# Gated-delta heads one after the other in offset streams, with the recurrent-unit half of the output product between their half levels

## The diff under test

The heads go one after the other, unrolled. Head h does its levels in banks 0 to 2 or 4 to 6; between its half levels stand the output steps of head h-1 and, from level 5 on, the input steps of head h+1. Banks 3 and 7 hold sums of the output product: behind every half level TensorE does one `out_part`, three matmuls of the product's recurrent-unit half (128 parts in all, 96 in the levels, the rest behind the last head and in the norm). VectorE adds each finished sum to the residual (`out_add`, 16 times). The slots of `w_out` are reordered, recurrent-unit rows first, so that slots 2 to 7 are split inside the head stage; the output product behind the norm keeps the delta heads' half, with an evacuation each slot. The staging copy of q, k and v goes; the scaling of v and the copy of beta go from VectorE to ScalarE. The spread of the norm's factor uses six banks and then two.

```diff
--- before.py
+++ after.py
@@ sync_program @@
+    def out_w(i):
+        load(S_OUT, i, 0, wov[:, 8 - 8 * (i // 8):16 - 8 * (i // 8), 256 * (i % 8):256 * (i % 8) + 256])
     for i in range(4):
...
+    old_state(0)
+    old_state(1)
+    out_w(4)
+    out_w(5)
+    ready = {0: (6,), 2: (7,), 3: (8,), 4: (9,), 6: (10,)}
+    for h in range(HG):
+        for i in ready.get(h, ()):
+            out_w(i)
+        new_states(h)
+        if h + 2 < HG:
+            sp.wait_ge(m.o_s2[h % 2], 16 * (h // 2 + 1))
+            sp.wait_ge(m.o_s8[h % 2], 16 * (h // 2 + 1))
+            old_state(h + 2)
+    for i in range(11, 16):
+        out_w(i)
...
@@ tensor_program @@
-    with pe.Fori(0, HG // 2) as t:
-        heads(t)
+    def keys_rows(h):
+        b, g, q, k, v = head(h)
+        pe.wait_ge(m.head_end, h + 1)
+        for d, y in ((0, k), (1, v)):
+            for c0, n, c in TOK:
+                tr(ps[0:n, b + d, 128 * c:128 * c + 128], y[:, c0:c0 + n], 128)
+        pe.wait_ge(m.g_row, h + 1)
+        mm(ps[:, b + 2, 0:NT], m.ones[0:8, :], g.rows[0:8, 1, :], True, True)
+        mm(ps[:, b, 384:512], m.ones[0:8, :], g.rows[0:8, 0, 0:128], True, True)
+        mm(ps[:, b + 1, 384:512], m.ones[0:8, :], g.rows[0:8, 0, 128:256], True, True)
+        mm(ps[:, b + 2, NT:NT + NS], m.ones[0:8, :], g.rows[0:8, 0, SEQ:NT], True, True).then_inc(m.g_bb, 1)
+    def grams(h):
+        b, g, q, k, v = head(h)
+        pe.wait_ge(m.g_eb, h + 1)
+        for d, y in ((2, k), (1, q)):
+            for c0, n, c in TOK:
+                last = mm(ps[0:n, b + d, c0:c0 + n], k[:, c0:c0 + n], y[:, c0:c0 + n], True, True)
+        last.then_inc(m.g_gram, 1)
...
+    def samples_old(h):
+        b, g, q, k, v = head(h)
+        pe.wait_ge(m.s8_full[h % 2], 16 * (h // 2 + 1))
+        for s in range(BS):
+            last = mm(ps[:, b + 1, 288 + 8 * s:296 + 8 * s], g.S8[:, s, :],
+                      g.kq[:, s, :, :].rearrange("p a t -> p (a t)"), True, True)
+        last.then_inc(m.g_xs, 1)
...
+    def samples_new(h):
+        b, g, q, k, v = head(h)
+        pe.wait_ge(m.g_vm, h + 1)
+        for d in range(2):
+            last = mm(ps[:, b + 2 - 2 * d, :], g.kd[0:NS, 2, :],
+                      g.Vm[0:NS, 4 * d:4 * d + 4, :].rearrange("p b v -> p (b v)"), True, True)
+        last.then_inc(m.g_ds, 1)
+    def out_part(i):
+        unit, k = i // 8, i % 8
+        slot, n = unit // 2, unit % 2
+        if k == 0:
+            pe.wait_ge(m.split_done, S_OUT + slot + 1)
+            if unit >= 2:
+                pe.wait_ge(m.out_ev, unit - 1)
+        wh, wl = slot_parts(S_OUT, slot, 8)
+        last = products(ps[:, 3 + 4 * n, 0:NT], wh[:, k, 128 * n:128 * n + 128], wl[:, k, 128 * n:128 * n + 128],
+                        m.Bh[:, 8 + k, :], m.Bl[:, 8 + k, :], k == 0, k == 7)
+        if k == 7:
+            last.then_inc(m.slot_used if n else m.out_mm, 1)
+    def levels(h):
+        g = 12 * h
+        level_q(h, 1)
+        out_part(g)
+        if h > 0:
+            value0(h - 1)
+        level_t(h, 1)
+        if h > 0:
+            samples_old(h - 1)
+        out_part(g + 1)
+        level_q(h, 2)
+        if h > 0:
+            state1(h - 1)
+        out_part(g + 2)
+        level_t(h, 2)
+        if h > 0:
+            cross1(h - 1)
+        out_part(g + 3)
+        level_q(h, 3)
+        out_part(g + 4)
+        if h > 0:
+            value1(h - 1)
+        level_t(h, 3)
+        out_part(g + 5)
+        if h > 0:
+            state2(h - 1)
+        level_q(h, 4)
+        out_part(g + 6)
+        if h > 0:
+            samples_new(h - 1)
+        level_t(h, 4)
+        out_part(g + 7)
+        level_q(h, 5)
+        out_part(g + 8)
+        if h + 1 < HG:
+            keys_rows(h + 1)
+        level_t(h, 5)
+        out_part(g + 9)
+        if h + 1 < HG:
+            grams(h + 1)
+        level_q(h, 6)
+        out_part(g + 10)
+        level_t(h, 6)
+        out_part(g + 11)
+        if h + 1 < HG:
+            first_t(h + 1)
+    keys_rows(0)
+    grams(0)
+    first_t(0)
+    pe.wait_ge(m.mixl_done, 1)
+    for h in range(HG):
+        levels(h)
+    value0(HG - 1)
+    for i in range(96, 100):
+        out_part(i)
+    samples_old(HG - 1)
+    for i in range(100, 102):
+        out_part(i)
...
+    samples_new(HG - 1)
+    for i in range(114, 120):
+        out_part(i)
...
+    for i in range(120, 128):
+        out_part(i)
     pe.wait_ge(m.on_ref, BASE["on_ref"] + 1)
-    for h in range(HG):
-        last = to_all(m.rs8[0:8, :], h, h)
+    for h in range(6):
+        last = to_all(m.rs8[0:8, :], h, h + h // 3)
+    last.then_inc(m.on_mm, 1)
+    pe.wait_ge(m.on_half, BASE["on_half"] + 1)
+    for h in range(6, 8):
+        last = to_all(m.rs8[0:8, :], h, h - 6)
     last.then_inc(m.on_mm, 1)
     pe.wait_ge(m.og_done, BASE["og_done"] + 1)
     pe.wait_ge(m.mixl_done, 2)
-    with pe.Fori(0, 4) as t:
-        k16(S_OUT, t, *B, None, 0)
+    for j in range(8):
+        wh, wl = slot_parts(S_OUT, j, 8)
+        pe.wait_ge(m.split_done, S_OUT + j + 9)
+        for k in range(8):
+            for n in range(2):
+                last = products(ps[:, 2 * (j % 4) + n, 0:NT], wh[:, k, 128 * n:128 * n + 128],
+                                wl[:, k, 128 * n:128 * n + 128], m.Bh[:, k, :], m.Bl[:, k, :], k == 0, k == 7)
+        last.then_inc(m.slot_used, 1)
...
@@ scalar_program @@
+    def head_in(h):
+        b, g = 4 * (h % 2), m.g[h % 2]
+        act.wait_ge(m.g_row, h + 1)
+        act.wait_ge(m.g_bb, h + 1)
+        for d, y, q in ((0, g.kd, 6), (1, g.vb, 0)):
             for c, n in ((0, 128), (1, 128), (2, NS)):
-                last = A(g.kd[0:n, c, :], ps[0:n, b, 128 * c:128 * c + 128], ACT.Copy,
-                         scale=g.sc1[0:n, 6 + c:7 + c])
-            last.then_inc(m.g_kd, 1)
-        for x, b, g in both:
-            act.wait_ge(m.g_diff, 2 * t + (x + 1))
-            A(g.Eb[:], ps[:, b + 2, 0:NT], ACT.Exp).then_inc(m.g_eb, 1)
-            A(g.dec[:, 0:SEQ], g.dec[:, 0:SEQ], ACT.Exp)
-            A(g.dec[0:NS, SEQ:NT], g.dec[0:NS, SEQ:NT], ACT.Exp).then_inc(m.g_dec, 1)
-        for x, b, g in both:
-            act.wait_ge(m.g_v0, 2 * t + (x + 1))
-            A(g.vn[:, 0, :], ps[:, b, 0:128], ACT.Copy).then_inc(m.g_vn0, 1)
-        for x, b, g in both:
-            act.wait_ge(m.g_xs, 2 * t + (x + 1))
-            old = ps[:, b + 3, 64:128].rearrange("p (b a t) -> p b a t", b=BS, a=2)
-            A(g.XT[:].rearrange("p (b t) -> p b t", b=BS), old[:, :, 0, :], ACT.Copy).then_inc(m.g_xt, 1)
-            A(g.oS[:].rearrange("p (b t) -> p b t", b=BS), old[:, :, 1, :], ACT.Copy)
-        for x, b, g in both:
-            act.wait_ge(m.g_s1, 2 * t + (x + 1))
-            A(g.S1[:], ps[:, b, 128:256], ACT.Copy).then_inc(m.g_s1c, 1)
-        for x, b, g in both:
-            act.wait_ge(m.g_v1, 2 * t + (x + 1))
-            A(g.vn[:, 1, :], ps[:, b + 2, 128:256], ACT.Copy).then_inc(m.g_vn1, 1)
-            act.wait_ge(m.g_vs, 2 * t + (x + 1))
-            A(g.vn[0:NS, 2, :], ps[0:NS, b + 3, 384:512], ACT.Copy).then_inc(m.g_vns, 1)
-    with act.Fori(0, HG // 2) as t:
-        heads(t)
-
-
+                last = A(y[0:n, c, :], ps[0:n, b + d, 128 * c:128 * c + 128], ACT.Copy,
+                         scale=g.sc1[0:n, q + c:q + c + 1])
+        last.then_inc(m.g_kd, 1)
+        A(g.BB[:, 0:SEQ].rearrange("p (c n) -> p c n", c=2), ps[:, b:b + 2, 384:512], ACT.Copy)
+        act.wait_ge(m.g_diff, h + 1)
+        A(g.BB[:, SEQ:NT], ps[:, b + 2, NT:NT + NS], ACT.Copy)
+        A(g.Eb[:], ps[:, b + 2, 0:NT], ACT.Exp).then_inc(m.g_eb, 1)
+        A(g.dec[:, 0:SEQ], g.dec[:, 0:SEQ], ACT.Exp)
+        A(g.dec[0:NS, SEQ:NT], g.dec[0:NS, SEQ:NT], ACT.Exp).then_inc(m.g_dec, 1)
...
+    head_in(0)
+    levels(0)
+    levels(1)
+    split(S_OUT, 2, 0)
+    levels(2)
+    split(S_OUT, 3, 0)
+    levels(3)
+    levels(4)
+    split(S_OUT, 4, 0)
...
@@ vector_program @@
...
+    def samples_new(h):
+        b, g, _ = head(h)
+        dve.wait_ge(m.g_ds, h + 1)
+        s8 = g.S8[:].rearrange("p b v -> p (b v)")
+        TT(s8[:, 0:512], s8[:, 0:512], ps[:, b + 2, :], ADD)
+        TT(s8[:, 512:1024], s8[:, 512:1024], ps[:, b, :], ADD).then_inc(m.s8_done, 1)
+        dve.wait_ge(m.s8_done, h + 1)
+        V.tensor_copy(g.sc1[:, 0:1], m.scal[:, 0, 0:1]).then_inc(m.head_end, 1)
+    def out_add(unit):
+        if unit % 2:
+            dve.wait_ge(m.slot_used, S_OUT + unit // 2 + 1)
+        else:
+            dve.wait_ge(m.out_mm, unit // 2 + 1)
+        x = m.hT[:, unit, :]
+        TT(x, x, ps[:, 3 + 4 * (unit % 2), 0:NT], ADD).then_inc(m.out_ev, 1)
+    def out_step(i):
+        if i % 8 == 7:
+            out_add(i // 8)
+    def levels(h):
+        g = 12 * h
+        level_q(h, 1)
+        level_t(h, 1)
+        if h in (2, 3):
+            split(S_OUT, h, 0)
+        if h >= 5:
+            split(S_OUT, h - 1, 0)
+        if h > 0:
+            samples_old(h - 1)
+        out_step(g)
+        level_q(h, 2)
```

(268 more changed lines are left out.)

115 lines of the change are left out of this document (19 added, 96 removed).

## What the kernel has to compute

```python
def _mixer_ab(hn, ...):
    qkv, z, b_raw, a_raw, lx, ly = jnp.split(hn @ w_in, cuts, axis=-1)
    ...                                   # convolution, norms of q and k, beta, g
    o, s_new = _gated_delta(q, k, v, beta, g, s0)       # 8 heads, 128 x 128 states
    o = _rmsnorm(o, gdn_norm_g) * jax.nn.silu(z)
    ...                                   # RG-LRU: hs
    ob = hs * jax.nn.gelu(ly)
    mix = jnp.concatenate([o.reshape(B, L, GDN_WIDTH), ob], axis=-1) @ w_out
    return mix, s_new, ...

def _gated_delta(q, k, v, beta, g, s0):
    ...
    a = jnp.where(strict, jnp.einsum('nbhcd,nbhsd->nbhcs', kb, kc) * decay, 0.0)
    sol = lax.linalg.triangular_solve(a + eye, rhs, left_side=True, lower=True)
    ...
    def step(s, xs):
        v_new = u_i - jnp.einsum('bhcd,bhde->bhce', w_i, s)
        o_i = (jnp.einsum('bhcd,bhde->bhce', q_i * jnp.exp(g_i)[..., None], s)
               + jnp.einsum('bhcs,bhse->bhce', qk_i, v_new))
        ...

# the trunk: h = h + mix, then the MLP and the per-layer input of layer 0, then layer 1 (MLA)
```

## Baseline

| | before |
|---|---|
| median of 3 runs | 3172.3 us (3170.67 to 3175.01) |
| profiled execution: its time, its span | 3171.3 us, 3169.5 us |
| PE busy | 3034.8 us (96%) |
| DVE busy | 1601.1 us (51%) |
| ACT busy | 1136.4 us (36%) |
| granted TensorE clock, mean | 0.963 |
| HBM | 456.57 MB, 144 GB/s |
| head stage, four turns | 384 to 618 us of the span |
| norm and gate of the heads' outputs | 618 to 651 us |
| output product | 651 to 752 us |

### Its profile

The page is one execution under the profiler, slowest core; times in us unless marked ns, Lnnn a source line. Parts: engine busy times, 40 slices in busy tenths (PEclk is TensorE's granted clock), DMA queues, the critical chain, the costliest instruction groups (busy, mean ns, idle before and its releaser), DMA issues.

```text
span 3169.5 us, 52723 instructions
## 1 busy us (share of the span) xinstructions
PE 3034.8 (96%) x21878; PEld 2881.8 (91%) x21878; DVE 1601.1 (51%) x1740; ACT 1136.4 (36%) x1110; POOL 151.8 (5%) x139
## 2 busy tenths in 40 slices
...
GB/s 202 160 160 122 130 29 28 69 104 166 159 168 163 165 166 160 170 159 168 163 156 134 112 133 61 129 166 174 160 160 170 161 166 164 162 169 160 170 150 94
DMA packets 455785, 456.57 MB, mean 144 GB/s; under 512 B 22120, under 2 KB 440105, under 8 KB 455575
## 3 DMA queue, kind: packets, MB, share of 16 engines
...
HBM read 446.97 MB, written 8.22 MB: 144 GB/s over the span
## 4 chain that ended last, share of the span: by engine, by line
PE 91%; DVE 5%; ACT 2%; issue 1%; POOL 0%; DMA 0%; ACTq 0%; SPq 0%; DVEq 0%; POOLq 0%
PE ps L1299 88%; PE ps L1306 3%; ACT Wh L1329 1%; DVE Wl L1774 1%; DVE TT L2120 0%; DVE S L2143 0%; DVE ckT L2335 0%; DVE hT L1803 0%; DVE mx L2347 0%; DMA xtok<-in_x_prompt 0%; DVE Al L1834 0%; ACT L1329 0%; DVE gt L2228 0%; DVE gt L2226 0%; DVE rc L2252 0%
## 5 line engine op out<-in xcount | busy, mean ns | idle before, releaser
L1774 DVE TENSOR_TENSOR Wl<-W,Wh 128x2048 fp32r<-128x2048 f32 (+2 forms) x408 | 909.1, 2230 | 1072.8 <-ACT Wh L1329 1072.5
L1329 ACT ACTIVATE Wh<-W 128x2048 fp32r<-128x2048 f32 (+2 forms) x408 | 758.0, 1860 | 1170.9 <-PE ps L1299 1170.6
L1299 PE MATMUL ps<-Ah,Wh 128*128 128x288 f32 x3344 | 992.0, 297 | 16.1 <-DVE Wl L1774 16.1
L1299 PE MATMUL ps<-Ah,Wl 128*128 128x288 f32 x3344 | 989.7, 296 | 0.0
L1299 PE MATMUL ps<-Al,Wh 128*128 128x288 f32 x3344 | 989.6, 296 | 0.0
L1299 PE MATMUL ps<-Bh,Wh 128*128 128x288 f32 x2704 | 798.0, 295 | 10.3 <-DVE Bl L2162 10.3
L1299 PE MATMUL ps<-Bh,Wl 128*128 128x288 f32 x2704 | 799.3, 296 | 0.0
L1299 PE MATMUL ps<-Bl,Wh 128*128 128x288 f32 x2704 | 799.3, 296 | 0.0
L1299 PEld LDWEIGHTS ps<-Ah,Wh 128*128 128x128 f32 x3344 | 629.3, 188 | 21.4 <-DVE Wl L1774 13.5
L1299 PEld LDWEIGHTS ps<-Al,Wh 128*128 128x128 f32 x3344 | 629.8, 188 | 0.6
L1299 PEld LDWEIGHTS ps<-Ah,Wl 128*128 128x128 f32 x3344 | 629.6, 188 | 0.3
...
## 6 DMA issues: line engine op xcount, KB each, us to landing
W<-in_w_up SPq DMA_DIRECT2D x128, 1024.0 KB, 5.3
W<-in_w_down SPq DMA_DIRECT2D x128, 1024.0 KB, 5.5
...
```

What stands on the lines that cost most here:

```text
L1299: return m.nc.tensor.matmul(out, w, x, start=start, stop=stop)
L1329: last = A(x, w, ACT.Copy)
L1774: last = TT(low, w, f(high), SUB)
```

## Expected

The prediction took the round trip between TensorE and VectorE as the bound around the change. Its terms, +27 - 5 - 51 = -29 us, left -22 us after unseen waits: 3150 us, range 3120 to 3182.

## Measured

Faster: a run takes 0.77% less time than it did.

| | before | after |
|---|---|---|
| median | 3172.1 us (3170.67 to 3175.01, 4 runs) | 3149.4 us (3147.44 to 3153.61, 4 runs) |
| ratio | 1 | 0.9923, 95% interval 0.9904 to 0.9942 |
| profiled span | 3169.5 us | 3145.4 us |
| granted clock, whole span | 0.963 | 0.978 |
| start of the norm (squares) | 620.2 us | 650.1 us |

What follows compares the result with a forecast made beforehand.

Steps and rivals of the forecast that it cites:

- a level of one head alone: In the head stage, one level of one head is a chain of 3.27 us whether or not another head shares it.
- a head in the streams: In the head stage, 19.6 us of levels and 9.5 us of overhang make 29 us a head, 232 us for eight.
- head stage longer by: The head stage takes 261 us instead of 234, +27 us, with the moved 51 us of output matmuls inside.
- norm shorter by: The norm behind the heads, 33 us before, loses about 5 us, its gaps holding output parts.
- product shorter by: The output product behind the norm loses half of its 768 matmuls, 384 x 132 ns = 51 us.
- unseen waits: Over the whole kernel, some waits not seen beforehand reduce the summed gain from -29 us to -22 us.
- filling, emptying and splits: In the head stage, some 29 us beside the eight heads' 232 us; a split is 2.2 us in five heads.
- what does not fit into the gaps: In each head, sample states, keys, Gram products and VectorE's sample additions don't fit the level loop's gaps: 9.5 us.
- the wait of the Gram products for ScalarE's exponentials: In each head's input, Gram products wait for ScalarE's exponentials; one of the steps in the 9.5 us overhang.
- a clock near 1.0: In the head stage, TensorE gets denser, so its granted clock comes near 1.0, from near 0.74 before.
- The other side that it named: In-order TensorE waits at nearly every half level, clock near 0.74, a head 35 us, kernel 3195 us; chance of slower 0.20.

## Afterwards

### Why the prediction was right

**What made the kernel faster.** Half of the output product, 384 matmuls or 51 us, left the path behind the norm, and the head stage, which took in all but the 24 matmuls that run in the norm, became 29.8 us longer, not 51. It could, because the parts keep TensorE's granted clock up: with 96 of the 128 parts put behind the norm again, the kernel took 3236 us, the clock in the heads was 0.60 instead of 0.95, and a head cost 37.1 us instead of 30.7. With unread matmuls of the same shape in their places, and else only a wait for their weights, it took 3182 us at a clock of 0.92, 54 us less with more to do. That the matmuls are useful is worth the other 32 us (3182 to 3149). A part runs while VectorE works on the level: with the parts in it a level of one head took 3.16 us.

**The sum, term by term.**

| step | predicted | measured |
|---|---|---|
| a level of one head alone | 3.27 us | 3.16 us |
| a head in the streams | 29 us | 28.9 us at clock 1.00, 30.7 us at 0.94 |
| head stage longer by | 27 us | 29.8 us |
| norm shorter by | 5 us | 3.3 us |
| product shorter by | 51 us | 50.6 us, by difference |
| in all | -22 us, after 7 us for unseen waits | -22.7 us (medians), -24.1 us (spans) |
| kernel | 3150 us | 3149.4 us |

*How much of the match is luck.* The terms gave -29 us, and 7 us were then given up for unseen waits, a size that no row showed; the terms missed by 4.9 us (spans) to 6.3 us (medians), so this guess came out nearly right. In the head stage two misses offset each other: five heads that begin 30.7 us apart instead of 29 make 8.5 us more, and the stage is only 2.8 us over its forecast, so the rest, mainly the 29 us put down for filling, emptying and splits, was some 6 us less.

*The head.* The prediction took 19.6 us for six levels and put 9.5 us over them for what does not fit into the gaps. The second head ran its whole period at full clock in 28.9 us, 9.3 us over. From the third on the clock dips in each head, where a level behind the sample products runs at half clock: the same eleven instructions took 1.32 us in the second head and 2.36 us in the fifth. Together with the 50 matmuls ahead of them (6.15 and 6.79 us) that is 1.7 of the 1.8 us between the two heads. The splits of `w_out` are not what makes these heads longer: the fifth has none and takes 30.7 us as well. The chain of waits of the change, where those two stand:

```profile
423.62 6.15 PE ps L1432 x50
...
429.88 1.32 PE ps L1432 x11
...
513.84 6.79 PE ps L1432 x50
...
520.84 2.36 PE ps L1432 x11
```

*What the overhang is made of.* Among the steps that don't fit into the gaps the prediction named the wait of the Gram products for ScalarE's exponentials. With ScalarE's key copies moved behind the exponentials that wait fell from 2.4 to 1.6 us, heads came 29.5 us apart, and the kernel took 3137.7 us: the step is right, and it is one of several. The clock in these heads was 0.97 instead of 0.94, so not all of the 1.2 us a head need be that wait.

*The clock.* The prediction expected a clock near 1.0 because TensorE gets denser, and got 0.94 to 1.00 in the heads; it counted all work in the stage at full clock. It did not see how much hung on that: it gave the denser TensorE as a reason, and not that this density hangs on the parts: the streams without the parts have a lower clock (0.60) than the pairs had (0.74). The other side that it named, a clock that stays low and heads of 35 us, 3195 us (its own terms give 3191 us without and 3198 us with the 7 us for waits), is what happens, and worse, when the parts are taken out: 37.1 us and 3236 us. With one unread matmul instead of three at each place the clock was 0.72, a head 34.1 us, and the kernel 3223 us.

The Trainium skill, page "TensorE: Matmul & The Clock Gate", section "HAM oscillation — how this bites in real kernels", describes a loop whose waits let TensorE's clock fall on every turn, so that each turn pays again. The trace of the kernel without the 96 parts agrees: in stretches of 20 us its clock goes 0.67, 0.50, 0.67, 0.50, with the low stretches where a head starts (566.3 and 603.4 us), and late in each of the two heads it is 1.00 (553 to 557 and 590 to 594 us). The page's waits are for DMA, and here they are for VectorE and ScalarE.

```profile
540.00:560.00 20.00, 19.13 (x94) 15.94 (x93) 7.46 (x18) 1.26 (x6) 0.00 (x0) 0.67 0.01 3
560.00:580.00 20.00, 17.55 (x69) 14.19 (x69) 9.39 (x30) 2.94 (x12) 0.00 (x0) 0.50 0.19 53
580.00:600.00 20.00, 18.19 (x89) 14.94 (x89) 9.49 (x21) 0.99 (x5) 0.00 (x0) 0.67 0.01 4
600.00:620.00 20.00, 18.49 (x78) 15.34 (x76) 7.52 (x26) 2.94 (x12) 0.00 (x0) 0.50 0.18 52
```

**What neither half of the change brings alone.** The streams with the clock held by unread matmuls, and with only 32 of the parts moved, took 3182 us, 1.0023 of before (1.0010 to 1.0035): no gain. The pairs of the kernel before, with 300 unread matmuls that lifted the clock from 0.74 to between 0.83 and 0.91, took 3173 us, 1.0003 of before (0.9988 to 1.0017): no gain either, though the 39.6 us of matmuls made the stage only 3.9 us longer. Of what was run, only useful matmuls in the gaps of the streams gave a gain. The streams make room for them: a head in a pair uses four PSUM banks, so two use all eight, and a head in the streams uses three, which leaves one for a sum of the product. Real parts between pairs were not tried.
